# A channel mixer's float32 products split into rounded parts and rests, three one-pass products each, with a ring of six split weight units

## Chip, cores and metric

One Trainium2 chip, all 8 of its cores, each running the same program on its own part of the tokens. The metric is the device time of the slowest core in microseconds (us), taken as the median of several runs. All matrices are float32.

## What is computed

One layer of a hybrid trunk: a mixer of gated convolution and gated DeltaNet, then a ConvGLU channel mixer, for 1024 latent tokens on a 16 x 64 grid and 128 context tokens. The change lies in the channel mixer:

```python
D_MODEL = 1024
D_FF = ((8 * D_MODEL // 3 + 127) // 128) * 128      # 2816
def conv_glu(h, row_len, w_up, ffn_conv_w, w_down):
    u, gt = jnp.split(h @ w_up, 2, axis=-1)
    gt = grid_conv3x3(gt, ffn_conv_w, row_len)
    return (jax.nn.gelu(gt) * u) @ w_down
def block(...):
    ...
    h = rmsnorm(x, norm2_w) * (1 + scale2) + shift2
    x = x + gate2 * conv_glu(h, row_len, w_up, ffn_conv_w, w_down)
```

## The kernel before

Features lie on the 128 partitions, tokens along the free dimension. Each core takes eight columns of the grid and 16 context tokens, W8 = 144 tokens, and with a halo column on each side for the 3x3 convolution W10 = 178. The gate half of the up projection is computed for 178 tokens, the up half and the down projection for 144.

All weights stream from HBM in units of 512 KB, [128, 1024] float32: eight blocks of 128x128. `load(u)` (L461) on the SyncE queue brings unit u into its landing slot; from the output projection on there are twelve slots in turn (`raw`, `wF`, `wX`), and a slot is loaded again once the unit twelve back is done with (`blk_done`). `landed` waits for the DMA.

Stages in order: a first projection over all 1152 tokens, already with split weights (`wH`, `wL`) and inputs (`hH`, `hL`) in float32r, in columns of 384 (L1639 to L1652; ScalarE makes the high part at L761, GpSimd the rest at L613); the window's projection in float32; the scan; the output projection (L1958, eight units, with the sums of squares of L1996); the second norm, which ScalarE and VectorE write into `h2` in two halves (L1516 to L1521); the channel mixer; the final norm.

The channel mixer has 66 units. The list FFN gives their order: gate 0, up 0, gate 1, up 1, gate 2, up 2, down 0, gate 3, up 3, down 1, and so on, so that from the third block on a round is gate f, up f, down f-2, and down f is unit 3f+6. There are FB = 22 blocks of 128 hidden features.

- TensorE, `mixer_unit` (L2011): a gate or up unit is eight products of a weight block by `h2` (178 columns) or `h2u` (its inner 144) into one PSUM bank (L2027); a down unit is eight products by `prod`, each into its own region (L2018). A gate unit of block f waits until the convolution of block f-2 has read its bank, an up unit until product f-2 has read its own, a down unit for product f.
- VectorE: `conv9(f)` (L1526 to L1545), nine weighted shifts of the gate bank, then `product(f-1)` (L1557).
- ScalarE: `gelu(f)` (L1091), after `conv9(f)`.
- GpSimd: nothing in this stage.

Each engine works its instructions in program order; a wait holds everything behind it on the same engine.

Of the kernel before, what the change touches and what calls it, by code (L numbers as in the profile page):

```python
# [35 lines left out]
H = 4  # L36
# [37 lines left out]
FEATS = 4  # L74
U_K, U_AB, U_V, U_Q, U_CONV, U_GATE, U_ADA, U_OUT, U_FFN = 0, 4, 5, 9, 13, 25, 29, 61, 69
# [61 lines left out]
def build(nc, const, core, xT, xW, s0, wts, y_out, s_out):  # L137
# [56 lines left out]
    def blk(n):  # L194
        return R0 + n * BLK
# [65 lines left out]
    for d in range(2):  # L261
# [23 lines left out]
    h2u = put("h2u", [P, KT, W8])  # L285
# [4 lines left out]
    rstd3 = put("rstd3", [P, W8])  # L290

# [8 lines left out]
    names = ("sq_tok cst_in mat_in ones_in x_in0 x_in1 x_in2 x_in3 xw_in bias_set z_init oz act_step sc_ready ada_used ada_second "  # L300
             "modrow_ready modps_ready mod_ready sq_ready sq_used sq_last st_done rstd_ready u_ready hH_ready hL_ready "
             "sqw_ready wst_done wst_read rstdw_ready uw_ready wh_ready wl_ready blk_done side_free0 "
             "side_free1 conv_done tanh_done qkv_done abt_ready g_act g_dve g_pe sc_tab tok_ps tok_done tok_out0 tok_out1 "
             "ssk_done vtok_ps vtok_done vtok_out0 vtok_out1 grow_out level_in0 level_in1 level_in2 level_in3 low_in0 "
             "low_in1 low_out level_mask level_sum level_exp kk_done level_done lane0 lane1 lane2 lane_free solved low_in2 o_tok o_tok_ctx o_turned uw10_ready h2u_ready gwin_in "
             "w_evac gtanh q_ready conv_ready gate_ready mixc_ready qk_done qd_ready p_sum pt_ready qsq_ready M1_ps M1_copy "
             "M2_ps tx_diag o_copied o_squared o_sums o_rs o_gated o_mixed x1_in last_squared h2_ready conv9_done "
             "gelu_done p_done y_ready y_sent dve_step pool_step win_exp gwin_out st_out s0_in sum_squared "
             "x_done").split()
# [50 lines left out]
    def landed(eng, u):  # L360
        eng.wait_ge(unit_in[slot(u)], 16 * sum(slot(v) == slot(u) for v in range(u + 1)))

# [93 lines left out]
    with nc.Block() as block:  # L456
# [3 lines left out]
        def _(sp):  # L460
            def load(u):  # L461

                last = before(u)
                if last is not None:
                    sp.wait_ge(s["wl_ready" if last < U_Q else "blk_done"], last + 1)
                elif RAW <= slot(u) < 2 * RAW:
                    sp.wait_ge(s["blk_done"], 8 + (slot(u) - RAW) // 2)
# [100 lines left out]
            sp.wait_ge(s["tok_out0"], 16 * 5)  # L568
            sp.wait_ge(s["tok_out1"], 16 * 4)
            sp.wait_ge(s["vtok_out0"], 16 * 5)  # L570
            sp.wait_ge(s["vtok_out1"], 16 * 4)
# [35 lines left out]
        def _(pool):  # L607
# [26 lines left out]
            def window_input():  # L634

                pool.wait_ge(s["mod_ready"], 2 * FEATS)
                pool.wait_ge(s["rstdw_ready"], 1)
# [31 lines left out]
            def window_queries():  # L669
# [3 lines left out]
                pool.wait_ge(s["oz"], 1)  # L673
# [77 lines left out]

        @block.scalar
        def _(act):
# [23 lines left out]
            act.wait_ge(s["bias_set"], 1)  # L777
# [34 lines left out]
            A(sqW[:], uW[:], ACT.Square).then_inc(s["sqw_ready"], 1)  # L812
# [3 lines left out]
            act.wait_ge(s["z_init"], 1)  # L816
# [12 lines left out]
            def value_tokens(n):  # L829
                act.wait_ge(s["vtok_ps"], n + 1)  # L830
                if n >= 2:
                    act.wait_ge(s[f"vtok_out{n % 2}"], 16 * (n // 2))
                else:
                    act.wait_ge(s[f"tok_out{n % 2}"], 16 * (5 - n % 2))
                A(stage[n % 2][:], heads(2 + n % 2), ACT.Copy).then_inc(s["vtok_done"], 1)
                act.wait_ge(s["vtok_done"], n + 1)
                act.dma_start(tok_d[:, n, H:2 * H, :], stage[n % 2][:]).then_inc(s[f"vtok_out{n % 2}"], 16)
# [72 lines left out]
            def window_norm():  # L910
                act.wait_ge(s["wst_done"], 1)
                A(rstdW[:], ps[:, ADA_PS, 0:W12], ACT.Ln, scale=1.0 / D, bias=biases[:, 0:1]).then_inc(s["wst_read"], 1)
                act.wait_ge(s["wst_read"], 1)
                A(rstdW[:], rstdW[:], ACT.Exp, scale=-0.5).then_inc(s["rstdw_ready"], 1)
# [31 lines left out]
            def window_block(u):  # L946
# [12 lines left out]
                else:  # L959
                    if u == U_GATE:  # L960
                        for n in range(2):
                            act.wait_ge(s[f"vtok_out{n}"], 16 * (5 - n))
# [98 lines left out]
            A(oSq[:], oW[:], ACT.Square).then_inc(s["o_squared"], 1)  # L1061
            act.wait_ge(s["o_sums"], 1)
# [5 lines left out]
            A(rsO[:], rsO[:], ACT.Exp, scale=-0.5).then_inc(s["o_rs"], 1)  # L1068
# [13 lines left out]
            for k in range(2):  # L1082
# [3 lines left out]
                A(h2u[:, c, 0:L8], h2[:, c, ROWS:ROWS + L8], ACT.Copy)  # L1086
# [1014 lines left out]
```

## Time and profile before

| | |
|---|---|
| Median of 3 runs | 645.98 us (639.66 to 647.12) |
| Span of the profiled execution | 674.0 us on its slowest core, core 2 |
| All cores, profiled | 668.7 to 674.0 us |
| TensorE, matmul | 586.7 us, 87% of the span |
| VectorE | 409.8 us, 61% |
| ScalarE | 189.5 us, 28% |
| GpSimd | 183.0 us, 27% |

A profile is one execution, 28 us longer here than the median of the timed ones. In its rows L2027 is line 2027 of the kernel. PE is TensorE's matmul, PEld its weight load; a float32 product is recorded as two matmuls with a load each. PEclk, or granted clock, is the share of 2.4 GHz that TensorE was given. DVE is VectorE, ACT is ScalarE, POOL is GpSimd.

### The profile page before, as it was taken

The numbers are of one execution on the slowest core, as the hardware profiler recorded it, in microseconds if no ns is written. First come the engines' busy times: TensorE is split into PE (matmuls) and PEld (weight loads), VectorE is DVE, ScalarE is ACT, GpSimd is POOL, SyncE is SP. The second block draws the span as 40 slices with busy tenths as digits, with TensorE's granted clock in tenths as the row PEclk, the third lists the DMA queues.
The fourth block names the chain that finished last, engine by engine and source line by source line (L and its number), as shares of the span: only waits on it lengthen the run. The fifth ranks groups of instructions, "written<-read, shape, count | busy, mean of one in ns | idle before, by whom it ended". The sixth has DMA issues, their size and how long they took to land.

```text
span 674.0 us, 11329 instructions; the slowest of 8 cores (668.7 to 674.0 us)
## 1 busy us (share of the span) xinstructions
PE 586.7 (87%) x4510; PEld 542.1 (80%) x4510; DVE 409.8 (61%) x919; ACT 189.5 (28%) x411; POOL 183.0 (27%) x213
## 2 busy tenths in 40 slices
PE   0579899789597799769999998988879999999994
PEld 0358899789597799769778785778879999999993
DVE  2277568456868689961678886922374554445543
ACT  3643441345221432212334333343320000000003
POOL 0100147102845215498503999300000000000000
PEclk9979899899786688756789997969978888888888
DMA  8979010222544566911566766392736666666401
GB/s 245 326 201 290 34 60 10 92 104 55 115 107 127 163 204 190 297 34 63 146 203 230 251 251 208 112 318 85 248 107 207 202 207 211 204 206 209 136 1 35
DMA packets 55112, 109.43 MB, mean 162 GB/s; under 512 B 19340, under 2 KB 31188, under 8 KB 54548
## 3 DMA queue, kind: packets, MB, share of 16 engines
q1 hardware_dynamic: 52468, 103.99, 49.8%
q10 hardware_dynamic: 2592, 4.72, 1.8%
q8 instruction: 36, 0.59, 0.4%
q14 instruction: 16, 0.13, 0.1%
HBM read 101.64 MB, written 7.05 MB: 161 GB/s over the span
## 4 chain that ended last, share of the span: by engine, by line
PE 56%; DVE 22%; POOL 6%; ACT 6%; SPq 4%; issue 3%; DMA 3%; ACTq 0%; DVEq 0%
PE ps L2027 17%; PE ps L2018 8%; DVE acc L1208 5%; PE ps L1650 5%; PE ps L1777 5%; PE ps L1861 4%; DMA araw<-wts 3%; POOL lanes_late L726 3%; POOL ptmp L723 3%; DVE ptmp L1331 3%; SPq L479 3%; PE ps L1958 3%; DVE lanes L1334 3%; PE ps L1652 2%; DVE acc L1206 2%
## 5 line engine op out<-in xcount | busy, mean ns | idle before, releaser
L1650 PE MATMUL ps<-hH,wH 128*128 128x384 f32 x216 | 78.7, 364 | 2.4 <-ACT zp L857 2.4
L1652 PE MATMUL ps<-hL,wH 128*128 128x384 f32 x216 | 76.2, 353 | 0.0
L1543 DVE SCALAR_TENSOR_TENSOR fa<-ps,cst,fa 128x120 f32<-128x120 f32 (+1 forms) x176 | 60.7, 345 | 6.2
L613 POOL TENSOR_TENSOR wL<-raw,wH 128x1024 fp32r<-128x1024 f32 x8 | 19.5, 2437 | 134.9 <-ACT wH L761 134.9
L1650 PE MATMUL ps<-hH,wL 128*128 128x384 f32 x216 | 52.5, 353 | 0.0
L1536 DVE TENSOR_SCALAR fa<-ps,cst 128x128 f32<-128x128 f32 x22 | 7.7, 351 | 73.0 <-PE ps L2027 73.0
L1777 PE MATMUL ps<-uW,raw 128*128 128x212 f32 (+1 forms) x192 | 49.5, 432 | 1.6 <-ACT zp L857 1.6
L1091 ACT ACTIVATE fa<-fa 128x144 f32<-128x144 f32 x22 | 7.1, 323 | 152.4 <-DVE fa L1543 152.4
L1777 PEld LDWEIGHTS ps<-uW,raw 128*128 128x128 f32 x192 | 45.8, 261 | 2.7 <-issue 2.1
L723 POOL TENSOR_TENSOR ptmp<-XT,lanes_late 128x31 f32<-128x31 f32 (+15 forms) x62 | 36.2, 584 | 39.0 <-DVE lanes_late L1324 34.3
L1650 PEld LDWEIGHTS ps<-hH,wH 128*128 128x128 f32 x216 | 43.1, 200 | 4.4 <-issue 4.3
L1652 PEld LDWEIGHTS ps<-hL,wH 128*128 128x128 f32 x216 | 43.3, 200 | 0.0
L1650 PEld LDWEIGHTS ps<-hH,wL 128*128 128x128 f32 x216 | 41.6, 200 | 0.0
L726 POOL TENSOR_TENSOR lanes_late<-lanes_late,ptmp 128x31 f32<-128x31 f32 (+15 forms) x62 | 38.6, 622 | 4.9
L1208 DVE SCALAR_TENSOR_TENSOR acc<-zp,wqk,acc 128x1024 f32<-128x1024 f32 (+1 forms) x32 | 39.2, 1264 | 0.6
L2027 PE MATMUL ps<-h,wF 128*128 128x178 f32 x160 | 31.0, 357 | 0.0
L1206 DVE TENSOR_SCALAR acc<-zp,wqk 128x1024 f32<-128x1024 f32 (+1 forms) x16 | 16.2, 1056 | 23.3 <-ACT zp L857 23.3
L2027 PEld LDWEIGHTS ps<-h,wF 128*128 128x128 f32 x160 | 29.3, 222 | 0.0
L1367 DVE SCALAR_TENSOR_TENSOR Y<-ps,SC,vb 128x128 f32<-128x128 f32 x64 | 18.0, 343 | 17.9 <-PE ps L1861 17.8
L2027 PE MATMUL ps<-h,raw 128*128 128x178 f32 x112 | 22.9, 369 | 5.0 <-DVE h L1521 5.0
L1777 PE MATMUL ps<-uW,wF 128*128 128x212 f32 (+1 forms) x128 | 27.0, 378 | 0.0
L1024 ACT ACTIVATE Y<-ps 128x512 f32<-128x512 f32 x18 | 10.8, 598 | 56.1 <-PE ps L1861 56.1
(304 smaller groups left out, 1307.7 us busy)
## 6 DMA issues: line engine op xcount, KB each, us to landing
raw<-wts SPq DMA_DIRECT2D x61, 512.0 KB, 4.5
wF<-wts SPq DMA_DIRECT2D x50, 512.0 KB, 4.8
wX<-wts SPq DMA_DIRECT2D x24, 512.0 KB, 4.4
kv<-tok_d SPq DMA_DIRECT2D x18, 512.0 KB, 5.8
araw<-wts SPq DMA_DIRECT2D x16, 512.0 KB, 10.2
X<-xT SPq DMA_DIRECT2D x4, 1152.0 KB, 13.1
tok_d<-stage ACTq DMA_DIRECT2D x18, 256.0 KB, 2.8
gbA<-grow_d SPq DMA_DIRECT2D x18, 128.0 KB, 5.0
```

The costliest lines, as they stand in the source:

```text
L479: sp.dma_start(ada_slot(a).rearrange("p (k n) -> p k n", k=4), src).then_inc(sem, 16)
L723: gp.tensor_tensor(tmp, XT[g][:, j:j + 1, k:Q].broadcast_to([P, k, n]), lanes_late[:, 0:k, j:j + 1].broadcast_to([P, k, n]), ALU.mult).the ...
L726: gp.tensor_tensor(lanes_late[:, 0:k, k:Q], lanes_late[:, 0:k, k:Q], tmp, ALU.subtract).then_inc(done_with, 1)
L1206: last = V.tensor_scalar(dst, src, w(tap), None, ALU.mult)
L1208: last = V.scalar_tensor_tensor(dst, src, w(tap), dst, ALU.mult, ALU.add)
L1543: last = V.scalar_tensor_tensor(out, lat[:, dx:dx + COLS, rows_in], w(dy, dx), out, ALU.mult, ALU.add)
L1650: last = M(bank3(side, n), lhs, hH[k][:, c], start=(k == 0 and not lo), stop=bool(lo and k == KT - 1))
L1652: M(bank3(side, n), lhs, hL[k][:, c], start=False, stop=False)
L1777: last = M(ps[:, W_BANKS[i % 2], 0:n], block_of(u, k), src[:, k, :], start=(k == 0), stop=(k == KT - 1))
L1861: last = M(ps[:, k, h * P:h * P + P], left(h), right(h), start=True, stop=True)
L2018: last = M(ps[:, b // 3, W8 * (b % 3):W8 * (b % 3) + W8], block_of(u, b), prod[:, f % 3, :], start=(f == 0 and b % 3 == 0), stop=(f == FB ...
L2027: last = M(ps[:, bank, 0:src.shape[2]], block_of(u, k), src[:, k, :], start=(k == 0), stop=(k == KT - 1))
```

## The change

The mixer's weights, `h2`, `h2u` and `prod` are each split into a high part, rounded to float32r by a copy, and a low part, the difference, rounded as well. Each float32 product becomes three float32r products: high weight by high input, low weight by high input, high weight by low input. Split weights live in six pairs of tiles `fs`, used in turn (RING = 6). ScalarE makes the high parts of all units, GpSimd the low parts of gate and up units, VectorE those of down units. A landing slot is free once its unit is split. A high part may overwrite its ring place once the unit six back is multiplied. Several semaphores are merged into one, to make room for the new ones, with no other wait in their place.

```diff
+RING = 6
 ...
-    h2u = put("h2u", [P, KT, W8])
+    h2s = [put(f"h2s{lo}", [P, KT, W10], F32R) for lo in range(2)]
+    h2us = [put(f"h2us{lo}", [P, KT, W8], F32R) for lo in range(2)]
+    prods = [put(f"prods{lo}", [P, 3, W8], F32R) for lo in range(2)]
 ...
@@ sync, load(u) @@
-                if last is not None:
+                if last is not None and last >= U_FFN:
+                    sp.wait_ge(*split_done(last - U_FFN))
+                elif last is not None:
@@ gpsimd @@
+            def mixer_low(i):
+                pool.wait_ge(s["fh_ready"], i + 1)
+                gp.tensor_tensor(split_unit(1, i)[:], landing(U_FFN + i), split_unit(0, i)[:].bitcast(F32),
+                                 ALU.subtract).then_inc(s["fl_ready"], 1)
+            for i, (kind, f) in enumerate(FFN):
+                if i == RING - 2:
 ...
+                if kind != "down":
+                    mixer_low(i)
@@ scalar @@
+            def mixer_high(i):
+                landed(act, U_FFN + i)
+                if i >= RING:
+                    act.wait_ge(s["blk_done"], U_FFN + i - RING + 1)
+                A(split_unit(0, i)[:], landing(U_FFN + i), ACT.Copy).then_inc(s["fh_ready"], 1)
 
             for b in range(KT - 1):
                 act.wait_ge(s["x_done"], b + 1)
                 A(sq2[:, b, :], X1[:, b, :], ACT.Square).then_inc(s["sum_squared"], 1)
+                if b < RING:
+                    if b == 0:
+                        act.wait_ge(s["o_mixed"], 1)
+                    mixer_high(b)
 ...
+            def product_high(f):
+                act.wait_ge(s["p_done"], f + 1)
+                if f >= 3:
+                    act.wait_ge(s["blk_done"], U_FFN + FFN.index(("down", f - 3)) + 1)
+                A(prods[0][:, f % 3, :], prod[:, f % 3, :], ACT.Copy).then_inc(s["prod_hi"], 1)
 
             for f in range(FB):
                 gelu(f)
+                for i in range(RING + 3 * f, RING + 3 * f + 3):
+                    if i < len(FFN):
+                        mixer_high(i)
+                if f:
+                    product_high(f - 1)
+            product_high(FB - 1)
@@ vector @@
+            for k in range(2):
+                c = slice(4 * k, 4 * k + 4)
+                dve.wait_ge(s["h2hi_ready"], k + 1)
+                V.tensor_tensor(h2s[1][:, c, :], h2[:, c, :], h2s[0][:, c, :].bitcast(F32), ALU.subtract).then_inc(s["h2lo_ready"], 1)
 ...
             for f in range(FB):
                 conv9(f)
                 if f:
                     product(f - 1)
+                    down_low(f - 1)
+                    product_low(f - 1)
             product(FB - 1)
+            down_low(FB - 1)
+            product_low(FB - 1)
@@ tensor @@
             def mixer_unit(i, kind, f):
-                u = U_FFN + i
-                landed(pe, u)
+                pe.wait_ge(*split_done(i))
                 if kind == "down":
-                    pe.wait_ge(s["p_done"], f + 1)
-                    for b in range(KT):
-                        last = M(ps[:, b // 3, W8 * (b % 3):W8 * (b % 3) + W8], block_of(u, b), prod[:, f % 3, :],
-                                 start=(f == 0 and b % 3 == 0), stop=(f == FB - 1), skip_group_check=True)
+                    pe.wait_ge(s["prod_lo"], f + 1)
+                    for lw, lx in ((0, 0), (1, 0), (0, 1)):
+                        for b in range(KT):
+                            last = M(ps[:, b // 3, W8 * (b % 3):W8 * (b % 3) + W8], split_unit(lw, i)[:, b * P:b * P + P],
+                                     prods[lx][:, f % 3, :], start=(f == 0 and b % 3 == 0 and not lw and not lx),
+                                     stop=(f == FB - 1 and bool(lx)), skip_group_check=True)
```

`down_low(f)` and `product_low(f)` are VectorE's subtractions for a down unit's weights and for `prod`, each after the high part; gate and up units have the same three passes over their eight blocks. `split_done(i)` names the semaphore and count of unit i's low part. The `...` in GpSimd's loop stands for the two copies that take `h2us`'s low part from `h2s`'s.

## Rows read from the trace of the kernel before

**Rows 1.** The page: its first line, and TensorE's granted clock in 40 slices.
```profile
span 674.0 us, 11329 instructions; the slowest of 8 cores (668.7 to 674.0 us)
...
PEclk9979899899786688756789997969978888888888
```

**Rows 2.** A window: us; PE, PEld, DVE, ACT, POOL busy; PEclk; DMA.
```profile
560.00:580.00 20.00, 20.00 (x129) 20.00 (x129) 11.23 (x39) 0.97 (x3) 0.00 (x0) 0.81 0.65 201
```

**Rows 3.** Chain of waits from 480 us: start us, us, what; the mixer's ends.
```profile
492.00 16.83 PE ps L2027 x96
...
654.13 7.02 PE ps L2018 x48
```

**Rows 4.** Timeline of PE in the mixer: start us, us, what, records.
```profile
549.26 3.10 PE L2027 MATMUL ps<-h,wX 128*128 128x178 f32 x16
552.18 2.54 PE L2027 MATMUL ps<-h2u,wX 128*128 128x144 f32 x16
554.54 2.54 PE L2018 MATMUL ps<-prod,raw 128*128 128x144 f32 x16
```

**Rows 5.** Float32r line L1650: its loads (ns min/median/max), and its timeline.
```profile
L1650 PEld LDWEIGHTS ps<-hH,wH x216: 186/188/338, 41.1 to 205.4; 128*128 128x128 f32 x108
...
153.43 0.34 PE L1650 MATMUL ps<-hH,wH 128*128 128x384 f32 x1
153.60 0.34 PE L1652 MATMUL ps<-hL,wH 128*128 128x384 f32 x1
```

**Rows 6.** Float32 lines L1996 and L1710: ns min/median/max, first and last start.
```profile
L1996 PEld LDWEIGHTS ps<-sq,cst x16: 187/188/190, 472.5 to 486.6; 128*128 128x128 f32 x16
...
L1710 PE MATMUL ps<-cst,abT x18: 257/258/278, 130.6 to 132.5; 16*128 16x16 f32 x18
```

**Rows 7.** PE in windows ahead of the mixer: us, busy (records), PEclk, DMA.
```profile
130.00:133.00 3.00, 3.00 (x25) 1.00 0.45 100
...
450.00:454.00 4.00, 4.00 (x21) 0.50 1.00 351
454.00:458.00 4.00, 4.00 (x21) 0.52 0.84 335
458.00:462.00 4.00, 4.00 (x39) 1.00 0.29 109
```

**Rows 8.** Timeline of PE at the scan's end.
```profile
450.73 0.85 PE L1629 MATMUL ps<-cst,modrow_late 128*128 128x2 f32 x4
451.44 2.06 PE L1861 MATMUL ps<-vb,TT 128*128 128x128 f32 x8
453.29 0.85 PE L1629 MATMUL ps<-cst,modrow_late 128*128 128x2 f32 x4
454.00 3.76 PE L1861 MATMUL ps<-Y,ke 128*128 128x128 f32 x16
```

**Rows 9.** PE in the window in which the mixer begins.
```profile
492.00:496.00 4.00, 4.00 (x15) 0.58 0.01 2
```

**Rows 10.** Durations, ns min/median/max: ScalarE's, GpSimd's and VectorE's nearest operations.
```profile
L761 ACT ACTIVATE wH<-raw x9: 1040/1045/1061, 22.8 to 163.9; 128x1024 fp32r<-128x1024 f32 x9
...
L613 POOL TENSOR_TENSOR wL<-raw,wH x8: 2344/2392/2618, 23.9 to 165.0; 128x1024 fp32r<-128x1024 f32 x8
...
L1516 DVE TENSOR_TENSOR h<-h,rstd x2: 896/898/900, 489.2 to 491.8; 128x712 f32<-128x712 f32 x2
...
L1557 DVE TENSOR_TENSOR prod<-fa,ps x22: 294/294/305, 505.0 to 656.0; 128x144 f32<-128x144 f32 x22
...
L1091 ACT ACTIVATE fa<-fa x22: 322/323/325, 500.2 to 655.7; 128x144 f32<-128x144 f32 x22
```

**Rows 11.** Timeline of VectorE: h2's last write, a convolution's start, the product.
```profile
493.70 0.69 DVE L1521 TENSOR_SCALAR h<-h,win 128x64 f32<-128x64 f32 x4
...
560.04 0.35 DVE L1536 TENSOR_SCALAR fa<-ps,cst 128x128 f32<-128x128 f32 x1 [3.62 <-PE ps L2027]
...
563.77 0.29 DVE L1557 TENSOR_TENSOR prod<-fa,ps 128x144 f32<-128x144 f32 x1
```

More of the change, by code:

```diff
@@ L290, in build @@
     rstd3 = put("rstd3", [P, W8])
+    h2s = [put(f"h2s{lo}", [P, KT, W10], F32R) for lo in range(2)]
+    h2us = [put(f"h2us{lo}", [P, KT, W8], F32R) for lo in range(2)]
+    prods = [put(f"prods{lo}", [P, 3, W8], F32R) for lo in range(2)]
+    put = in_turn(147200, blk(24))
+    fs = [[put(f"fs{k}{lo}", [P, D], F32R) for lo in range(2)] for k in range(3)]
+    put = in_turn(200704, 229344)
+    fs += [[put(f"fs{k}{lo}", [P, D], F32R) for lo in range(2)] for k in range(3, RING)]
     ps = nc.alloc_psum_tensor("ps", [P, 8, 512], F32)
@@ L361, in landed, with split_done, split_unit @@
         eng.wait_ge(unit_in[slot(u)], 16 * sum(slot(v) == slot(u) for v in range(u + 1)))
+    def split_done(i):
+        kind, f = FFN[i]
+        if kind == "down":
+            return s["fd_ready"], f + 1
+        return s["fl_ready"], 2 * f + 1 + (kind == "up")
+    def split_unit(lo, i):
+        return fs[i % RING][lo]
     def ada_slot(a):
@@ L1522, in _ @@
                 last.then_inc(s["h2_ready"], 1)
+            for k in range(2):
+                c = slice(4 * k, 4 * k + 4)
+                dve.wait_ge(s["h2hi_ready"], k + 1)
+                V.tensor_tensor(h2s[1][:, c, :], h2[:, c, :], h2s[0][:, c, :].bitcast(F32), ALU.subtract).then_inc(s["h2lo_ready"], 1)
             def conv9(f):
@@ L1554, in product, with down_low, product_low @@
                 dve.wait_ge(s["blk_done"], U_FFN + FFN.index(("up", f)) + 1)
-                if f >= 3:
-                    dve.wait_ge(s["blk_done"], U_FFN + FFN.index(("down", f - 3)) + 1)
                 V.tensor_tensor(prod[:, f % 3, :], fa[:, f % 3, :], u[:, 0:W8], ALU.mult).then_inc(s["p_done"], 1)
+            def down_low(f):
+                i = FFN.index(("down", f))
+                dve.wait_ge(s["fh_ready"], i + 1)
+                V.tensor_tensor(split_unit(1, i)[:], landing(U_FFN + i), split_unit(0, i)[:].bitcast(F32),
+                                ALU.subtract).then_inc(s["fd_ready"], 1)
+            def product_low(f):
+                dve.wait_ge(s["prod_hi"], f + 1)
+                V.tensor_tensor(prods[1][:, f % 3, :], prod[:, f % 3, :], prods[0][:, f % 3, :].bitcast(F32),
+                                ALU.subtract).then_inc(s["prod_lo"], 1)
             for f in range(FB):
@@ L1682, in window_squares @@
                 pe.wait_ge(s["modrow_ready"], FEATS)
[L1683 removed]
+                pe.wait_ge(s["window_norm"], 1)
                 for k in range(KT):
                     last = M(ps[:, ADA_PS, 0:W12], mat("ones"), sqW[:, k, :], start=(k == 0), stop=(k == KT - 1))
[L1686 removed]
+                last.then_inc(s["window_norm"], 1)
             def key_tokens(n):
@@ L1984, in _ @@
                          start=False, stop=True)
-            last.then_inc(s["o_sums"], 1)
+            last.then_inc(s["o_norm"], 1)
             for b in range(2, 4):
@@ L2011, in mixer_unit @@
             def mixer_unit(i, kind, f):
[L2012 to L2013 removed]
+                pe.wait_ge(*split_done(i))
                 if kind == "down":
[L2015 to L2021 removed]
+                    pe.wait_ge(s["prod_lo"], f + 1)
[4 more added lines that the diff above has]
+                                     stop=(f == FB - 1 and bool(lx)), skip_group_check=True)
+                else:
+                    bank, src, ready = (3 + f % 2, h2s, ("h2hi_ready", "h2lo_ready")) if kind == "gate" else \
+                        (5 + f % 2, h2us, ("uhi_ready", "ulo_ready"))
                     if f >= 2:
                         pe.wait_ge(s["conv9_done" if kind == "gate" else "p_done"], f - 1)
[L2024 to L2027 removed]
+                    for lw, lx in ((0, 0), (1, 0), (0, 1)):
+                        for k in range(KT):
+                            if f == 0 and k % 4 == 0 and not lw:
+                                pe.wait_ge(s[ready[lx]], k // 4 + 1)
+                            last = M(ps[:, bank, 0:src[lx].shape[2]], split_unit(lw, i)[:, k * P:k * P + P], src[lx][:, k, :],
+                                     start=(k == 0 and not lw and not lx), stop=(k == KT - 1 and bool(lx)))
                 last.then_inc(s["blk_done"], 1)
```

85 lines of the change are left out of this document (41 added, 44 removed).

## The prediction

> **What bounds the kernel now.** I read the page first, for its slices. The span is 674.0 us, and in the last ten slices of 16.85 us TensorE's granted clock stands at 8 tenths [rows 1]. That is the channel mixer. The windows say it exactly: in 560 to 580 us PE is busy for 20.00 of 20.00 us at clock 0.81, while VectorE has 11.23 us, ScalarE 0.97 and GpSimd nothing [rows 2]. The chain of waits then gives its ends: the chain enters PE at 492.00 and leaves the last down products at 654.13 + 7.02 = 661.15 us [rows 3]. So the mixer is 169.2 us in which only the products count, and 13 us of tail follow it.
>
> The timeline shows the unit costs. A float32 product of 128x128 weights is two records, each with a weight load. A gate unit (8 products of 178 columns, 16 records) takes 552.18 - 549.26 = 2.92 us, 182.5 ns a record; an up or down unit (144 columns) 554.54 - 552.18 = 2.36 us, 147.5 ns [rows 4]. At 0.8125 of 2.4 GHz, 1.95 GHz, that is 356 and 288 cycles, twice the columns: two passes a record, four a product, the weight loads wholly behind them. A round of gate, up and down costs 7.65 us, and there are 22.
>
> **The change, part by part.** *Products.* Each unit's 8 float32 products become 24 float32r products: high weight by high input, low by high, high by low. Records per round go from 48 to 72. If columns alone counted, a round would fall from 4 x 466 x 8 cycles to 3 x 466 x 8. But every record also loads 128x128 weights, and that is what decides. The kernel already has float32r products in its first projection: their loads last 187 to 188 ns (the median of one line is 188) [rows 5], and a float32 load at the same full clock lasts 188 too [rows 6]. So I price a float32r load as a float32 load. What a load costs when the columns do not hide it is seen where few columns follow: 18 records with 16 columns start between 130.6 and 132.5 us, 1.9/17 = 112 ns apart [rows 6], where the window from 130 to 133 us stands at clock 1.00 [rows 7]. At half clock, twelve records (four with 2 columns, eight with 128) take 453.29 - 450.73 = 2.56 us, 213 ns each [rows 8]. Both are about 256 cycles of the granted clock (107 and 213 ns), for one load, and between them 131 ns at 1.95 GHz. A float32r record of 384 columns takes 153.60 - 153.43, about 0.175 us, at full clock [rows 5], 0.46 ns a column, so 144 columns are over after 66 ns and 178 after 81: under the 112 of the load. The mixer then runs at the pace of its loads: 24 a unit, 2.69 us at 2.4 GHz, 3.15 at 1.95 and 24 x 0.213 = 5.11 us at 1.2. Before, the columns covered the loads; after, nothing does. The pairing (loads of float32r with few columns) is not in the trace: below, it is bounded by the columns' 66 ns, above by what the whole float32 product costs, 295 ns.
>
> Here a rule of the Trainium skill can be weighed. The rows put a load at 112 ns at full clock and 213 at half, so it goes with the granted clock. "TensorE: Matmul & The Clock Gate", section "LDWEIGHTS (loading the stationary operand)", puts a load at its columns over 1.2 GHz, 107 ns, without a clock beside it. By the page the slow clock would cost nothing more than the full one, an estimate of 24 x 0.107 = 2.6 us a unit and some 170 us for 66; by the row it is 337 us. I go by the row.
>
> *Which clock.* PE idles ahead of the mixer and begins it at half clock: the window 492 to 496 is busy for 4.00 us at 0.58 on the mean [rows 9]: half clock for most of it, and then a rise behind float32 products that streamed without a break. What follows in the new kernel has columns in 144 or 178 of each load's 256 cycles. The nearest rows are those from 450.73 on: runs of 128-column products broken up by 2-column ones [rows 8]. In 450 to 454 PE was busy for 4.00 of 4.00 us at 0.50, in 454 to 458 again at 0.52, and it stood at 1.00 from 458 on, after sixteen unbroken 128-column products [rows 7, 8]. So an engine that is never idle, but whose time goes to loads, did not get its clock back there. The mixer has no unbroken stretch of that kind from its first unit to its last, and its stalls (next) make it less dense. I take half clock for the whole mixer.
>
> *Copies on ScalarE.* 66 high parts at 1.045 us [rows 10], the ones of a round after gelu(f): mixer_high(3f+6), (3f+7), (3f+8), which wait for units 3f, 3f+1, 3f+2; and behind these, in ScalarE's order, product_high(f-1). Unit 3f+2 is up(f+1), and the very next unit, 3f+3, is down(f-1), which needs product_low(f-1). So with up(f+1) done, PE waits for a 1.045 us copy whose result it needs six units later, then for the high part of the product (0.32 us [rows 10]), then for VectorE's low part, like the product's 0.29 us [rows 10], and four handovers, some 0.35 us in all (an estimate; the GpSimd and VectorE rows hand over in 0.05 to 0.15). That is a new stall of 2.0 us in each round with such a copy, f = 1 to 19: 38 us. Low bound 1.0 (if the copy could run ahead), high 3.0 with a VectorE queue behind. VectorE waits in product_low too, with conv9(f+1) queued behind it, and that in turn holds gelu(f+1); a round then needs 2.0 + 3.73 (560.04 to 563.77) + 0.29 [rows 11], 6.0 us, before up(f+2) may start, and PE's down and gate units take 10.2: covered.
>
> *Low parts.* GpSimd: 44 at 2.39 us [rows 10], 4.8 a round, and it is idle now. VectorE: 22 at about 1.3 (0.90 us for 712 elements [rows 10], scaled), beside its 4.0 a round. Both lie in a round of 17; uncovered they would be the bound only at a round below 7. *DMA:* the same 512 KB units; a landing slot now waits for the split of its tenant, twelve units back, and there is no wait to pay. The merged semaphores and renamed waits cost nothing: the same instructions wait for the same work.
>
> *Start.* h2's first half is copied (some 0.8 us for 712 elements on ScalarE), so PE starts 0.8 later, and stops again for the second, whose VectorE part ends at 493.70 + 0.69 = 494.39 [rows 11], copied by 495.2. Twenty more records at 0.213 end the first gate unit at 499.5.
>
> **The sum**, in the profiled execution: 499.5 + 65 x 5.11 (332.2) + 38 = 869.7 us in place of 661.15, and 0.6 more for the 16 float32 records of the last norm at half clock: + 209 us, a span of 883. The median shown, 645.98, lies 28 under the profiled span; I carry the addition over unscaled: **855 us**. With a load at 213 (measured), stalls between 1.0 and 3.0 and up to a tenth of the time at a higher clock the case's own range is 835 to 885.
>
> **Rivals.** *Loads bound it, but at a higher clock.* For it: most slices of the float32r projection stand at 9 tenths [rows 1], and fewer columns at work might be granted more than 0.81. Against it: the start at half clock and the rows of 450 to 457. At 2.4 GHz the 65 units take 175, the end is at 499.5 + 175 + 38 = 712 and the time 698; at 1.95 GHz 205, and 728.
>
> *Each product costs more than a load.* If a narrow float32r product takes what the float32 one does (295 and 365 ns), a round is 22.9 us and the time about 1020; if load and columns follow each other at half clock (213 + 120 or 148), 24.6 us and 1060. Against it: at full clock the 384-column records leave no room for a load in series, 160 + 107 against the 175 measured. Nothing narrower than 384 columns is there to exclude the first.
>
> *Not slower: the loads hide.* If a float32r load could be faster in a stream than its 188 ns record suggests, PE needs 66 to 81 ns a record, 5.1 us a round; then the stall chain decides: 2.0 + 3.73 + 0.29 + 1.6 for up and a handover, 7.75 us a round against 7.65, about 650 us. It takes over once a record costs (7.65 - 2.0)/72 = 78 ns or less; the row has 112. Beside it, the page named above has in "Weight-path perf modes — Fast Weight Load (FWL) and DoubleRow" that fast loading is on for 128 weights of a dtype other than FP32. If float32r counted as such this rival would hold; the equal 188 ns of both kinds of load [rows 5, 6] speaks against it. A gain of over 2% would need the stall to shrink as well.
>
> **Chances.** Half clock with bound loads 0.64; bound loads at a higher clock 0.17; costlier products 0.11; hidden loads 0.08, of which faster 0.02. Faster by over 2% 0.02, within 2% (about what a measurement can tell from no change) 0.06, slower 0.92. The range takes in the first two cases, 0.81: 690 to 900 us.
>
> **What would show it.** Right: 24 records a unit 213 ns apart, PEclk 5 through the mixer, PE near all busy but for a 2 us idle stretch before each down unit put down to VectorE's prods, a ScalarE copy just ahead of each product_high. Wrong: records 112 or 131 ns apart (the clock), 66 to 81 (the load price), 240 and more at full clock (the product price), or no idle before down (the stall).

## The result, and the profile after

| | before | after |
|---|---|---|
| Median | 646.55 us (639.66 to 689.35, 4 runs) | 920.33 us (917.71 to 922.46, 4 runs) |
| Ratio | | 1.430, 95% interval 1.421 to 1.438 |
| Span of the profiled execution | 674.0 us | 920.7 us |
| TensorE, matmul | 586.7 us, 87% | 748.5 us, 81% |
| VectorE | 409.8 us | 485.2 us |
| ScalarE | 189.5 us | 263.9 us |
| GpSimd | 183.0 us | 286.1 us |

The change makes the kernel 43% slower. In some executions, 689.35 here among them, the cores of one die show a lower granted clock and the time is some per cent longer: ratios and intervals are taken without them, medians and ranges with them. The page of the changed kernel, its first line and TensorE's granted clock in 40 slices of 23 us, as in [rows 1]:

```profile
span 920.7 us, 12649 instructions; the slowest of 8 cores (905.8 to 920.7 us)
...
PEclk9799989998995799977695555555555555555555
```

From slice 22 to the end TensorE has half its clock, 1.2 GHz. A window in the mixer, with the columns of [rows 2], shows that it isn't even full:

```profile
560.00:580.00 20.00, 16.12 (x77) 15.95 (x76) 7.13 (x15) 3.71 (x5) 5.21 (x3) 0.50 0.23 79
```

The timeline of PE, with the columns of [rows 4]; the first row is the mixer's second unit, up 0:

```profile
498.29 5.29 PE L2107 MATMUL ps<-h2us,fs 128*128 128x144 f32 x24
...
538.25 5.29 PE L2107 MATMUL ps<-h2us,fs 128*128 128x144 f32 x24
547.43 5.37 PE L2095 MATMUL ps<-prods,fs 128*128 128x144 f32 x24 [3.88 <-DVE prods L1629]
552.59 5.35 PE L2107 MATMUL ps<-h2s,fs 128*128 128x178 f32 x24
```

A unit is 24 records in 5.1 to 5.2 us from one start to the next, 212 to 216 ns a record, whether it has 144 columns or 178; ahead of the down unit PE stands idle for 3.88 us. The chain of waits, one round of it, tells what those 3.88 us are (the pieces left out are handovers of 0.04, 0.02 and 0.14 us):

```profile
533.31 10.25 PE ps L2107 x48
...
543.64 1.06 ACT fs L1107
544.70 0.22 ACT prods L1145
...
544.95 2.35 DVE prods L1629
...
547.43 5.37 PE ps L2095 x24
```

L1107 is `mixer_high`, L1145 `product_high`, L1629 `product_low`. The order is the one foreseen: up unit, copy, high part of the product, low part, down unit. But the last step, a subtraction of 144 columns, takes 2.35 us. The groups of lines give its share over the whole mixer, 71.7 us of idle PE (columns as in [rows 10] for the first row; in the other, busy us and mean ns, then the idle time before and who ended it):

```profile
L1629 DVE TENSOR_TENSOR prods<-prod,prods x22: 302/2335/2339, 525.5 to 893.9; 128x144 fp32r<-128x144 f32 x22
...
L2095 PE MATMUL ps<-prods,fs 128*128 128x144 f32 x528 | 117.5, 417 | 71.7 <-DVE prods L1629 71.7
```

The mean of the 22 is 1.97 us: 18 took some 2.34 us and four some 0.30. PE waited 19 times, 18 times for a long one (3.88 us) and at the end once for a short one (1.85). The timeline of all engines shows what stands beside a slow one:

```profile
544.78 2.34 POOL L774 TENSOR_TENSOR fs<-raw,fs 128x1024 fp32r<-128x1024 f32 x1 [2.74 <-ACT fs L1107]
544.95 2.33 DVE L1629 TENSOR_TENSOR prods<-prod,prods 128x144 fp32r<-128x144 f32 x1 [12.08 <-ACT prods L1145]
```

L774 is GpSimd's `mixer_low`, released by the same ScalarE copy that `product_high` is queued behind. It starts 0.17 us ahead of VectorE's subtraction, and that ends 0.16 us after it.

The theory taken from this to the chip has three parts: the pace is the weight loads', 24 a unit; the clock stands at half because PE enters the mixer at half and nothing in it brings the clock back; and a round has a stall of 4 us, half of it made by GpSimd, which holds VectorE up. Its rivals: columns or a price of each product set the pace; the stalls keep the clock down; the long subtraction is a price of its own.

### The profile page after: what moved, and what is told of

Same layout as the page of the kernel before. It is cut to its first block, busy times and chain, and to the rows that moved or that the text cites. A ratio compares the mean times of both kernels' runs of the same rounds, so it can differ in the third digit from the quotient of the medians.

```text
span 920.7 us, 12649 instructions; the slowest of 8 cores (905.8 to 920.7 us)
## 1 busy us (share of the span) xinstructions
PE 748.5 (81%) x5038; PEld 703.0 (76%) x5038; DVE 485.2 (53%) x965; ACT 263.9 (29%) x501; POOL 286.1 (31%) x261
## 4 chain that ended last, share of the span: by engine, by line
PE 60%; DVE 21%; ACT 5%; issue 5%; POOL 4%; SPq 3%; DMA 2%; ACTq 0%; DVEq 0%
PE ps L2107 24%; PE ps L2095 13%; DVE prods L1629 5%; PE ps L1938 4%; PE ps L1727 4%; DVE acc L1268 4%; PE ps L1854 3%; POOL lanes_late L745 2%; DMA araw<-wts 2%; POOL ptmp L742 2%; DVE ptmp L1391 2%; SPq L500 2%; DVE lanes L1394 2%; PE ps L1729 2%; DVE acc L1266 2%
## 5 line engine op out<-in xcount | busy, mean ns | idle before, releaser
L2095 PE MATMUL ps<-prods,fs 128*128 128x144 f32 x528 | 117.5, 417 | 71.7 <-DVE prods L1629 71.7
L2095 PEld LDWEIGHTS ps<-prods,fs 128*128 128x128 f32 x528 | 114.2, 331 | 75.0 <-issue 75.0
L1629 DVE TENSOR_TENSOR prods<-prod,prods 128x144 fp32r<-128x144 f32 x22 | 43.2, 1966 | 228.9 <-ACT prods L1145 228.9
L2107 PE MATMUL ps<-h2s,fs 128*128 128x178 f32 x528 | 118.0, 416 | 7.1 <-ACT h2s L1130 7.1
L2107 PEld LDWEIGHTS ps<-h2s,fs 128*128 128x128 f32 x528 | 115.3, 333 | 7.6 <-issue 6.1
L2107 PE MATMUL ps<-h2us,fs 128*128 128x144 f32 x528 | 116.5, 414 | 0.0
L2107 PEld LDWEIGHTS ps<-h2us,fs 128*128 128x128 f32 x528 | 115.3, 333 | 0.0
L774 POOL TENSOR_TENSOR fs<-raw,fs 128x1024 fp32r<-128x1024 f32 x14 | 32.8, 2349 | 124.7 <-ACT fs L1107 124.7
L774 POOL TENSOR_TENSOR fs<-wF,fs 128x1024 fp32r<-128x1024 f32 x15 | 35.2, 2350 | 111.4 <-ACT fs L1107 111.4
L1607 DVE SCALAR_TENSOR_TENSOR fa<-ps,cst,fa 128x120 f32<-128x120 f32 (+1 forms) x176 | 60.7, 345 | 6.2
L774 POOL TENSOR_TENSOR fs<-wX,fs 128x1024 fp32r<-128x1024 f32 x15 | 35.2, 2347 | 83.5 <-ACT fs L1107 83.5
L1107 ACT ACTIVATE fs<-raw 128x1024 fp32r<-128x1024 f32 x24 | 25.3, 1054 | 55.9 <-PE ps L2107 40.6
L1107 ACT ACTIVATE fs<-wF 128x1024 fp32r<-128x1024 f32 x22 | 23.2, 1055 | 63.1 <-PE ps L2107 57.0
```

The costliest lines, as they stand in the source:

```text
L774: gp.tensor_tensor(split_unit(1, i)[:], landing(U_FFN + i), split_unit(0, i)[:].bitcast(F32), ALU.subtract).then_inc(s["fl_ready"], 1)
L1107: A(split_unit(0, i)[:], landing(U_FFN + i), ACT.Copy).then_inc(s["fh_ready"], 1)
L1607: last = V.scalar_tensor_tensor(out, lat[:, dx:dx + COLS, rows_in], w(dy, dx), out, ALU.mult, ALU.add)
L1629: V.tensor_tensor(prods[1][:, f % 3, :], prod[:, f % 3, :], prods[0][:, f % 3, :].bitcast(F32), ALU.subtract).then_inc(s["prod_lo"], 1)
L2095: last = M(ps[:, b // 3, W8 * (b % 3):W8 * (b % 3) + W8], split_unit(lw, i)[:, b * P:b * P + P], prods[lx][:, f % 3, :], start=(f == 0 and ...
L2107: last = M(ps[:, bank, 0:src[lx].shape[2]], split_unit(lw, i)[:, k * P:k * P + P], src[lx][:, k, :], start=(k == 0 and not lw and not lx), ...
```

## The experiments

**e1_order: the copy out of the chain.** ScalarE makes the product's high part ahead of the round's three weight copies.

```diff
                 gelu(f)
+                if f:
+                    product_high(f - 1)
                 for i in range(RING + 3 * f, RING + 3 * f + 3):
                     if i < len(FFN):
                         mixer_high(i)
-                if f:
-                    product_high(f - 1)
```

> The changed kernel with one edit: on ScalarE product_high(f-1) stands before the three weight copies of its round, not behind them. Theory A (the idle stretch ahead of each down unit is the chain copy, product's high part, product's low part, 4.0 us, 19 times, all of it from the place of product_high): PE goes from up to down without idling, the mixer has 1584 records 213 ns apart at half clock, the time falls by 19 x 4.0 = 76 us, to about 844 us. Rival B (the down units wait for the low part of their weights, or VectorE is late anyway): the idle time stays at 2 us a round or more, the time at 880 us or above. The clock stays at half in both.

Measured 843.04 us (842.47 to 843.54), ratio 1.310, interval 1.307 to 1.313. That is 77.3 us less than the changed kernel, about the 18 stalls of 4.1 us and the last one of 2.0. PE's timeline has no idle time before a down unit; the last row is a window of PE:

```profile
551.49 5.32 PE L2095 MATMUL ps<-prods,fs 128*128 128x144 f32 x24
556.61 5.35 PE L2107 MATMUL ps<-h2s,fs 128*128 128x178 f32 x24
...
560.00:580.00 20.00, 20.00 (x96) 0.50 0.26 79
```

The whole stall hung on the order of ScalarE's instructions. The subtraction is nearly as long as before (a median of 2142 ns), but now lies beside PE's work. And with PE busy for 20.00 of 20.00 us the clock stays at 0.50: stalls are not what keeps it down.

**e2_pool_later: the hold alone.** ScalarE's order stays as the change has it; in 18 rounds GpSimd makes the low part of its up unit only after VectorE's low part of the product.

```diff
                 pool.wait_ge(s["fh_ready"], i + 1)
+                if i % 3 == 2 and 11 <= i < len(FFN) - 3:
+                    pool.wait_ge(s["prod_lo"], i // 3 - 2)
                 gp.tensor_tensor(split_unit(1, i)[:], landing(U_FFN + i), ...
```

> The changed kernel with one edit: GpSimd's subtraction for unit 3f+8 waits until VectorE's subtraction for product f-1 is done, so that the two never run at once; the place of product_high stays. Theory A (VectorE's 0.3 us subtraction takes 2.34 us only because GpSimd's subtraction of 2.34 us runs beside it): VectorE's subtraction takes 0.3 us in all rounds, the idle stretch ahead of a down unit falls from 3.9 to about 1.9 us, the time by 19 x 2.0 = 38 us, to about 882 us. Rival B (its float32r output of a small tile, or its handover from ScalarE, is slow by itself): it stays at 2.3 us, and the time at 920 us.

Measured 884.50 us (880.12 to 888.61), ratio 1.375, interval 1.366 to 1.383: 35.8 us less than the changed kernel, 2.0 us for each of the 18 rounds with a long subtraction. The subtraction (two lines further down here):

```profile
L1631 DVE TENSOR_TENSOR prods<-prod,prods x22: 299/309/309, 522.1 to 854.1; 128x144 fp32r<-128x144 f32 x22
```

The same instruction on the same data, 309 ns in place of 2335, with nothing changed but when GpSimd runs. So the stall of 4.1 us is two things: 2.1 of chain, and 2.0 of VectorE held by GpSimd.

**e4_twice: twice the columns on the same loads.** On e1_order, each gate and up product streams its columns twice, 356 and 288, into a bank twice as wide; the products are the same.

```diff
-                            last = M(ps[:, bank, 0:src[lx].shape[2]], split_unit(lw, i)[:, k * P:k * P + P], src[lx][:, k, :],
+                            w = src[lx].shape[2]
+                            last = M(ps[:, bank, 0:2 * w].rearrange("p (t n) -> p t n", t=2), split_unit(lw, i)[:, k * P:k * P + P],
+                                     src[lx][:, k, :].unsqueeze(1).broadcast_to([P, 2, w]),
```

> The kernel of e1 with every gate and up product streaming its columns twice (288 and 356 columns in place of 144 and 178; the second copy of the result lies in unused columns of the bank); the down units are as before. Theory A (the loads set the pace and the clock is low because columns fill too little of the time): the columns now cover the loads in two thirds of the units, the clock rises to 0.81 or 1.0 there, gate records are 148 to 183 ns apart and up records 120 to 148, a round takes 9.5 to 11.5 us in place of 15.4, the time 710 to 760 us although more is computed. Rival B (float32r products cost by their columns, or the clock is low for another reason): the records get longer, at half clock 297 and 240 ns, a round 18 us, the time 900 us.

Measured 730.25 us (725.51 to 734.99), ratio 1.135, interval 1.117 to 1.152. Twice the columns in two thirds of the records, and 113 us faster than e1_order. The windows of PE (us, busy and records, granted clock, DMA) show where it comes from:

```profile
492.00:496.00 4.00, 3.09 (x11) 0.50 0.11 41
496.00:500.00 4.00, 4.00 (x24) 0.86 0.02 4
500.00:504.00 4.00, 4.00 (x30) 1.00 0.65 224
560.00:580.00 20.00, 20.00 (x149) 1.00 0.47 169
```

It enters at half clock as the changed kernel does, and has the full clock by 500 us. The units:

```profile
567.99 4.14 PE L2108 MATMUL ps<-h2s,fs 128*128 128x356 f32 x24
571.97 3.36 PE L2108 MATMUL ps<-h2us,fs 128*128 128x288 f32 x24
575.17 2.80 PE L2095 MATMUL ps<-prods,fs 128*128 128x144 f32 x24
577.80 2.51 PE L2108 MATMUL ps<-h2s,fs 128*128 128x356 f32 x14
```

A gate record of 356 columns takes 3.98 / 24 = 166 ns and an up record of 288 takes 3.20 / 24 = 133 ns, 0.46 to 0.47 ns a column; a down record of 144 columns takes 2.63 / 24 = 110, where 0.46 ns a column would be 67. So 110 ns is the load, at full clock.

**e5_narrow: fewer columns.** The changed kernel, its gate and up products cut to 64 columns (the rest of the up projection is left out).

```diff
-                            last = M(ps[:, bank, 0:src[lx].shape[2]], split_unit(lw, i)[:, k * P:k * P + P], src[lx][:, k, :],
+                            last = M(ps[:, bank, 0:64], split_unit(lw, i)[:, k * P:k * P + P], src[lx][:, k, 0:64],
```

> The changed kernel with gate and up products cut to 64 columns (leaves out the other columns of the mixer's up projection). Theory that a record costs its weight load alone: records of gate and up units stay 213 ns apart at clock 0.50, units 5.1 us, time 915 to 925 as the changed kernel. Rival that load and columns add up to some part, or that the columns set some of the pace: gate units (178 columns, 148 ns at half clock) and up units (144, 120 ns) would lose up to 95 and 67 ns a record, 24 x 22 x (0.095 + 0.067) = 86 us, time about 835.

Measured 916.05 us in one run, 0.5% under the changed kernel:

```profile
547.51 5.26 PE L2107 MATMUL ps<-h2s,fs 128*128 128x64 f32 x24
552.58 5.31 PE L2107 MATMUL ps<-h2us,fs 128*128 128x64 f32 x24
```

A unit of 64 columns starts 5.07 us ahead of the next, as one of 178 did. Up to 178 columns cost nothing here.

**e3_warm: entering at full clock.** On e1_order, twenty idle float32 products of 178 columns run on PE while it would wait for `h2`.

```diff
             stats2(KT - 1).then_inc(s["st_done"], 1)
+            for b in range(20):
+                M(ps[:, 7, 0:W10], mat("ones"), sq2[:, b % KT, :], start=True, stop=True)
```

> The kernel with product_high moved ahead (e1) and 20 idle float32 products of 178 columns, 40 records, on TensorE between the second norm's sums and the mixer, where it idled for 6 us. They compute nothing that is used. Theory A (the mixer's pace of loads, with columns in 144 or 178 of each load's 256 cycles, can hold the full clock once it is there, but cannot win it back): records 112 ns apart from the start, the mixer some 177 us in place of 338, the time near 690 us. Rival B (such a stretch loses the clock within some microseconds, whatever came before): half clock soon after the start, the time within 10 us of e1, about 840 us.

Measured 836.85 us (835.87 to 839.00), but most cores are far below that. The cores of the profiled execution:

```profile
core 0: 678.0 us, clock 0.928
core 1: 835.1 us, clock 0.742
```

The other six lie at 671.2 to 680.9 us. Core 0 holds the full clock through the mixer, core 1 loses it at its start. Core 1's records there, and its windows:

```profile
482.82 0.66 PE L2109 MATMUL ps<-h2s,fs 128*128 128x178 f32 x4
485.26 4.02 PE L2109 MATMUL ps<-h2s,fs 128*128 128x178 f32 x20 [1.78 <-ACT h2s L1130]
...
484.00:488.00 4.00, 2.74 (x15) 0.74 0.16 62
488.00:492.00 4.00, 4.00 (x20) 0.50 0.24 56
600.00:620.00 20.00, 20.00 (x95) 0.50 0.23 79
```

One idle stretch of 1.78 us, then half clock to the end of the mixer, and a span 157 us longer than core 0's. The same program with the same instructions runs the mixer in either of two ways and stays in the one it falls into. Core 0 had an idle stretch of 1.77 us in the same place and kept its clock; what tells the two apart the traces don't show. It isn't the core: in the other two executions core 4 alone, and cores 0 and 3, had spans of 830 to 837 us.

**e6_fill: that idle stretch filled.** On e3_warm, seven more idle products between the fourth and fifth record.

```diff
                         for k in range(KT):
+                            if i == 0 and k == 4 and not lw and not lx:
+                                for b in range(7):
+                                    M(ps[:, 7, 0:W10], mat("ones"), sq2[:, b, :], start=True, stop=True)
```

> The kernel with product_high moved and TensorE filled ahead of the mixer (e3), and seven more idle float32 products in the gap between the first and second four blocks of the first gate unit, where TensorE waited 1.8 us. Theory A (of the eight cores of e3, core 1 alone lost the clock in that gap and could not win it back, the others had 671 to 681 us): with the gap filled all eight cores stay at 1.00 through the mixer, records 111 ns apart, the time 680 to 690 us, still 5% over the kernel before, since 72 loads of 111 ns are 8.0 us a round. Rival B (the core fell for another reason): a core or more still at half clock, the time at 835 us.

Measured 685.68 us (682.82 to 701.62, 8 runs), ratio 1.057, interval 1.050 to 1.064; all eight cores at 666.5 to 685.3 us in the profiled execution, and no core above 700 us in any of the eight. A window of the slowest:

```profile
600.00:620.00 20.00, 20.00 (x182) 20.00 (x181) 18.36 (x35) 9.87 (x14) 12.53 (x6) 1.00 0.53 197
```

182 records in 20 us are 110 ns each: the load's price at full clock. Against e1_order the clock is worth some 156 us of span (841.2 and 685.3). This is the best that was found for the changed arithmetic, and it is still slower than before: 72 loads of 110 ns make a round of 7.9 us. VectorE, at 18.36 us of 20 with the time in which it is held, has little room left either.

**e0_before and e9_before_fill: before again, and before with such idle products** (sixteen ahead of the mixer, four in its first unit).

```diff
+            for b in range(16):
+                M(ps[:, 7, 0:W10], mat("ones"), sq2[:, b % KT, :], start=True, stop=True)
 ...
+                        if i == 0 and k == 4:
+                            for b in range(4):
+                                M(ps[:, 7, 0:W10], mat("ones"), sq2[:, b, :], start=True, stop=True)
```

> The kernel before, unchanged, profiled once more. The profiled execution that the prediction rests on had a span of 674.0 us, 28 us over the median of the timed ones, and 0.81 of the clock through the mixer on all eight cores. Theory A (the timed runs near 645 have the full clock in the mixer, and 161 us at 1.95 GHz become 131 at 2.4): if this execution is a fast one, its span lies near 645 and its windows in the mixer at clock 1.00 for most of the time. Rival B (being profiled costs some 28 us wherever it is): a span of 670 or more, or a span near 645 with the mixer still at 0.81.

> The kernel before with TensorE filled ahead of its mixer: 16 idle float32 products behind the second norm's sums and 4 between the first and second four blocks of the first gate unit. Theory A (the mixer there begins at half clock too, but its own dense products win the clock back within 4 us): the first gate unit takes 1 to 3 us less, the time falls by at most 3 us, less than 0.5%, which the spread of its runs may hide. Rival B (the half clock reaches further in the timed runs than in the profiled one): 5 us or more.

The kernel before took 644.21, 661.88 and 675.17 us in three executions. The first of these, the one profiled, has a span of 642.4 us, and its mixer's window and units read so:

```profile
540.00:560.00 20.00, 20.00 (x154) 20.00 (x154) 12.14 (x43) 0.97 (x3) 0.00 (x0) 1.00 0.74 244
...
544.95 2.12 PE L2027 MATMUL ps<-h2u,raw 128*128 128x144 f32 x16
546.91 2.12 PE L2018 MATMUL ps<-prod,raw 128*128 128x144 f32 x16
548.87 2.58 PE L2027 MATMUL ps<-h,wF 128*128 128x178 f32 x16
551.29 0.90 PE L2027 MATMUL ps<-h2u,wF 128*128 128x144 f32 x6
```

The clock is 1.00, on all eight cores, where [rows 2] had 0.81, and a round takes 6.34 us (544.95 to 551.29) where [rows 4] made 7.65. The idle products are worth nothing to it: 647.14 us against 649.54, ratio 0.997, interval 0.993 to 1.002. The float32 stream finds its clock by itself.

**e7_two: two products a block.** On e6_fill, high weight by low input is left out of all units.

```diff
-                    for lw, lx in ((0, 0), (1, 0), (0, 1)):
+                    for lw, lx in ((0, 0), (1, 0)):
```

> e6 with two float32r products in place of three: high weight by low input is left out, so its result lacks that part. Theory A (the mixer is the sum of its loads and nothing else): 48 loads a round, 5.3 us, 58 us less than e6, about 627 us. Rival B (VectorE's subtractions with both inputs in SBUF wait for GpSimd's subtractions, and the reverse, so that the chain of convolution, product, weight rest and product rest, 3.7 + 0.3 + up to 3.4 + 0.3 us, becomes the bound): rounds of 7 to 8 us with TensorE idle ahead of the down units, the time 665 to 685 us.

Measured 726.20 us (723.62 to 728.78): a third of the records gone, and 40 us slower than e6_fill. Rival B had the hold, but not what it did: all cores lose the clock. Core 6, at the first down unit (a row of PE's timeline, two of VectorE's, then windows):

```profile
503.77 3.66 PE L2097 MATMUL ps<-prods,fs 128*128 128x144 f32 x16 [2.24 <-DVE prods L1629]
...
499.32 1.93 DVE L1624 TENSOR_TENSOR fs<-wF,fs 128x1024 fp32r<-128x1024 f32 x1
501.17 2.45 DVE L1629 TENSOR_TENSOR prods<-prod,prods 128x144 fp32r<-128x144 f32 x1
...
500.00:504.00 4.00, 1.76 (x15) 1.64 (x15) 4.00 (x4) 2.69 (x3) 4.00 (x3) 0.92 0.67 229
504.00:508.00 4.00, 4.00 (x20) 4.00 (x21) 3.72 (x13) 0.61 (x3) 4.00 (x2) 0.50 0.71 260
600.00:620.00 20.00, 20.00 (x96) 20.00 (x96) 14.05 (x31) 6.88 (x10) 9.87 (x5) 0.50 0.40 149
```

With fewer records PE reaches the first down unit while GpSimd is still at work. `down_low` (L1624) and `product_low` (L1629) take 1.93 and 2.45 us; at their 1.22 and 0.30 us they would have been over near 500.8, before PE was done with up 2 at 501.5 (an estimate from these rows). As they are, PE waits 2.24 us, and from 504 us on it stands at 0.50 and never idles again.

**e8_unheld: the same without VectorE's rests.** In e7_two VectorE makes no low parts in the mixer, and a down unit waits for the product's high part and multiplies high by high twice (the rests of the down projection are left out as well).

```diff
-            return s["fd_ready"], f + 1
+            return s["fh_ready"], i + 1
 ...
-                    down_low(f - 1)
-                    product_low(f - 1)
 ...
-                    pe.wait_ge(s["prod_lo"], f + 1)
+                    pe.wait_ge(s["prod_hi"], f + 1)
 ...
-                            last = M(ps[:, b // 3, W8 * (b % 3):W8 * (b % 3) + W8], split_unit(lw, i)[:, b * P:b * P + P],
+                            last = M(ps[:, b // 3, W8 * (b % 3):W8 * (b % 3) + W8], split_unit(0, i)[:, b * P:b * P + P],
```

> The same two products a block as in e7_two, but VectorE makes no rests in the mixer: neither the down units' weight rests nor the product's, so it has no operation with two inputs in SBUF there but the product's own plan of before, and TensorE waits for the product's rounded copy alone (the down units then multiply rounded by rounded twice; this leaves out, beside what e7_two leaves out, all rests of the down projection). Theory that the hold of VectorE by GpSimd made the 2.2 us stall before down 0, and the stall cost the clock: no idle before the first down units, granted clock 1.00 through the mixer on all cores, 48 records of 111 ns a round, 5.3 to 5.5 us, mixer some 120 us, time 625 to 640. Rival that two one-pass products a block are too few for the clock whatever VectorE does (or that the 0.79 us idle before up 2, which stays, is already enough): clock 0.50 again, 10.2 us a round, 715 to 725. Third: DMA becomes the bound (1.5 MB a round at some 351 GB/s is 4.5 us): clock falls late in the mixer, with idle PE put down to landings.

Measured 635.26 us (628.45 to 642.26). The profiled spans, 626.7 us and 721.8 in e7_two, lie 95 us apart with the same 48 records a round. It is no rival of the kernel before, since it leaves out much of the rests. The slowest core:

```profile
503.45 1.98 PE L2108 MATMUL ps<-h2us,fs 128*128 128x144 f32 x16 [0.80 <-DVE prod L1619]
...
540.00:560.00 20.00, 20.00 (x182) 20.00 (x181) 13.76 (x48) 13.96 (x20) 17.52 (x8) 1.00 0.89 300
```

The 0.80 us of idle PE are there as in e7_two (0.79) and cost no clock; without the wait of 2.24 us behind them it is 1.00 through the mixer, and a round takes 48 x 0.110 = 5.3 us. So that one wait cost some 95 us. The edit takes the rests themselves away and not only the hold; that the hold made the wait rests on the durations in e7_two.

## Why the prediction was wrong, point by point

The prediction said 855 us, 690 to 900; the time is 920.33. It leaned to slower, which came, and its first case, half clock with bound loads, is the one that came. Two of its terms were too small: the stall in each round, and the base that the addition was put on.

**Products: right.** A float32r load costs what a float32 load costs. At half clock it is 213 ns (5.11 a unit foreseen; 5.07 to 5.2 measured), at full clock 110 (112 foreseen), and fewer columns (e5_narrow) change nothing. The Trainium skill's "TensorE: Matmul & The Clock Gate", section "LDWEIGHTS (loading the stationary operand)", puts a load at its columns over 1.2 GHz, an estimate of 107 ns for 128. The runs come near that at full clock (110), and not at half (213); there the measurement decides, as the prediction had it.

**Which clock: right.** PE entered at half and stayed. The working named two grounds, the products' columns and the stalls that "make it less dense". e1_order takes the stalls away and the clock stays; e4_twice keeps the loads and adds columns, and it comes back. The first ground holds, the second was not needed: a stall can take the clock away (core 1 of e3_warm, e7_two), but it doesn't keep it down.

**Start: right, to 1.2 us.** The first gate unit ended at 498.3 (the up unit's start there) where 499.5 was foreseen.

**Copies on ScalarE: the first step that failed.** "That is a new stall of 2.0 us": the place, the order and the cause (a copy ahead of `product_high`) were right, and e1_order removes all of it by that order. The size was not. The term "VectorE's low part, like the product's 0.29 us [rows 10]" measured 2.35. The working set GpSimd's 2.39 us and VectorE's work in two separate sums, each found to have room in a round, and never asked whether they can run at once. The subtraction reads two operands in SBUF and L774 starts on the same release, so it is held until GpSimd is done; the row that priced it, L1557, reads one of its operands from PSUM (`prod<-fa,ps`) and had no GpSimd work beside it. With 4.1 us in place of 2.0 in 18 rounds (the last stall was 2.0) the addition grows by 18 x 2.1 = 38 us: 883 becomes 921 for a span of 920.7. The high bound, "3.0 with a VectorE queue behind", did not reach it either, since it too counted VectorE's own work alone.

The trace of before had the price, 150 us in. The timeline of VectorE and GpSimd in the first projection:

```profile
153.48 0.18 DVE L1259 TENSOR_TENSOR la<-GT,gL 128x36 f32<-128x36 f32 x1
153.53 2.40 POOL L613 TENSOR_TENSOR wL<-raw,wH 128x1024 fp32r<-128x1024 f32 x1 [21.79 <-ACT wH L761]
153.58 2.40 DVE L1260 TENSOR_TENSOR GT<-GT,gL 128x36 f32<-128x36 f32 x1
```

Two like operations of 36 columns in a row, the first 0.18 us, the second 2.40, and between their starts GpSimd's L613, the very operation that `mixer_low` repeats. From this row the stall is 1.045 + 0.32 + 2.4 + 0.35 = 4.1 us.

**The base: the second step that failed, by some 29 us.** "I carry the addition over unscaled" to the median of 645.98. The addition was made against a mixer at clock 0.81, but e0_before shows an execution at 1.00 with a span of 642.4, next to the median, and 22 x (7.65 - 6.34) = 29 us of its mixer gone. Its cores have mean clocks of 0.91 to 0.93, where the execution of 674.0 us had 0.84 to 0.88. The changed kernel has no such difference: its profiled span, 920.7, is its median. The working even noted that the profile lay 28 us above the median, and did not ask which of its stages that was. With both terms as measured: 645.98 + 209 + 38 + 29 = 922 for 920.33. Either miss alone would have left the sum inside 690 to 900 (893 or 884); it took both to leave it.

**Rivals.** Costlier products and hidden loads fall with e4_twice and e5_narrow. Loads at a higher clock, 698 us in the working with its stalls in, is a state that the mixer can be in: e6_fill, without stalls, measured 685.68. It takes an entry at full clock that the changed kernel doesn't have; with the changed kernel's stalls in, no run has it.

## What to carry to other kernels

When work is given to GpSimd and VectorE in the same stage, look in the trace for a VectorE operation with both inputs in SBUF beside a GpSimd one, and price a chain that crosses them by the duration in that row. Before a float32 product is split into three, set three weight loads against it, at one clock: at full clock they take 330 ns here, and the product of before 245 ns with 144 columns and 302 with 178 (e0_before: eight in 1.96 and 2.42 us). By these figures the two are even near 194 columns (an estimate: 330 over 1.70 ns a column), so this split could not pay even without stalls and at full clock, and e6_fill measured it 5.7% slower. And compare with the median only after finding which stage of the profiled execution ran at another clock than the timed ones.

## What the runs showed of the hardware that had not been expected

**GpSimd holds VectorE, for some operands only.** A subtraction of two SBUF operands took 302 ns alone and 2335 beside GpSimd's L774. In e6_fill, where GpSimd is at work for more of the time, `product_low` takes 296 ns (median) and `down_low` is the one that is held, 3.39 us here for 1.22 in the changed kernel:

```profile
560.70 2.39 POOL L774 TENSOR_TENSOR fs<-wF,fs 128x1024 fp32r<-128x1024 f32 x1 [0.28 <-ACT fs L1107]
560.78 3.39 DVE L1624 TENSOR_TENSOR fs<-raw,fs 128x1024 fp32r<-128x1024 f32 x1
...
L1607 DVE SCALAR_TENSOR_TENSOR fa<-ps,cst,fa x176: 341/343/353, 498.4 to 664.8; 128x120 f32<-128x120 f32 x132, 128x128 f32<-128x128 f32 x44
```

The convolution's L1607, which has one input in PSUM, is never longer than 353 ns in the same run, with GpSimd busy for 12.53 us of 20 beside it. The Trainium skill's "SBUF — State Buffer", section "🔬 SBUF: two separate sides", has this rule: GpSimd and VectorE share a pair of ports under an exclusive lock, which a VectorE operation with two SBUF inputs needs against a GpSimd one that reads SBUF; whichever starts first has it for its whole instruction, and the other waits. The traces agree: in the changed kernel the subtraction started 0.17 us after GpSimd's and ended 0.16 us after it.

**A stream paced by its loads stayed at the clock it had.** The cores of e3_warm ran one program in 671.2 to 680.9 us and in 835.1. At half clock such a stream did not win the clock back in any run (the changed kernel, e1_order, e2_pool_later, e5_narrow, core 1 of e3_warm, e7_two), though in e1_order, on core 1 of e3_warm and in e7_two PE was busy for 20.00 of 20.00 us. At full clock it stayed in e6_fill and e8_unheld; where it fell (core 1 of e3_warm, core 6 of e7_two) PE had idled just before, and two such stretches cost nothing (1.77 us on core 0 of e3_warm, 0.80 in e8_unheld). So a stall can cost many times its length: 2.24 us cost some 95 in e7_two. Full and half are not the only clocks on record. Core 0 of e7_two ran its first units at 0.81, and after an idle stretch of 1.39 us fell to 0.50. At 0.81 a unit of 16 loads took 2.11 us, 132 ns a load:

```profile
486.97 2.29 PE L2112 MATMUL ps<-h2us,fs 128*128 128x144 f32 x16
489.08 2.32 PE L2112 MATMUL ps<-h2s,fs 128*128 128x178 f32 x16
...
488.00:492.00 4.00, 4.00 (x32) 0.81 0.51 167
```

**A float32r column** takes 0.46 to 0.47 ns at full clock (356 columns in 166 ns, 288 in 133).
